# The first tile's convolution placed inside its own B branch, its LayerNorm among the second tile's gates, whole-tile transfers of x and y, and arena waits kept per byte

**Trace summary.** The page is one execution under the profiler, slowest core; times in us unless marked ns, Lnnn a source line. Parts: engine busy times, 40 slices in busy tenths (PEclk is TensorE's granted clock), DMA queues, the critical chain, the costliest instruction groups (busy, mean ns, idle before and its releaser), DMA issues.

```text
span 2790.2 us, 40119 instructions; the slowest of 8 cores (2777.8 to 2790.2 us)
## 1 busy us (share of the span) xinstructions
PE 2671.1 (96%) x13424; PEld 1270.4 (46%) x13424; DVE 995.7 (36%) x1529; ACT 885.3 (32%) x1491; POOL 1105.4 (40%) x1240
## 2 busy tenths in 40 slices
PE   6797999979999999999999999999999999999998
PEld 2353444434544444444544444444454444444443
DVE  2445112541335123544253321464324421254123
ACT  3333222522234223422232413541223422253112
POOL 3111443634443433723343434461335344356323
PEclk9898999999999999999999999999999999999999
DMA  9454656274769564465757956445666864626543
GB/s 175 94 80 68 89 70 84 32 107 67 102 103 227 77 112 61 64 98 84 104 84 154 178 91 89 64 61 93 93 95 108 182 99 73 91 32 91 80 71 76
DMA packets 222872, 265.33 MB, mean 95 GB/s; under 512 B 20432, under 2 KB 205776, under 8 KB 220624
## 3 DMA queue, kind: packets, MB, share of 16 engines
q0 software_dynamic: 190544, 202.39, 51.9%
q1 hardware_dynamic: 32128, 60.39, 7.9%
HBM read 439.67 MB, written 17.04 MB: 164 GB/s over the span
## 4 chain that ended last, share of the span: by engine, by line
PE 88%; DMA 3%; DVE 2%; SPq 2%; issue 2%; POOL 2%; ACT 1%; DVEq 0%; POOLq 0%; ACTq 0%
PE bank L529 83%; PE bank L773 2%; PE bank L432 2%; DMA ring<-ev_w_in 1%; DMA arena<-convw 1%; POOL arena L999 1%; SPq L701 1%; DVE arena L739 1%; DVE arena L991 1%; PE bank L808 0%; DMA h<-x 0%; PE bank L985 0%; SPq L837 0%; DVE xnT L435 0%; ACT junk L407 0%
## 5 line engine op out<-in xcount | busy, mean ns | idle before, releaser
L529 PE MATMUL bank<-xnT,ring 128*128 128x512 bf16 x5888 | 1316.4, 384 | 47.9 <-ACT arena L577 14.8
L529 PE MATMUL bank<-ring,arena 128*128 128x512 bf16 x5120 | 1127.8, 380 | 19.1 <-DVE arena L842 19.1
L551 DVE TENSOR_TENSOR h<-bank,h 128x512 f32<-128x512 f32 x640 | 441.4, 691 | 1348.5 <-PE bank L529 1297.7
L529 PEld LDWEIGHTS bank<-xnT,ring 128*128 128x128 bf16 x5888 | 579.0, 99 | 749.6 <-issue 89.3
L529 PEld LDWEIGHTS bank<-ring,arena 128*128 128x128 bf16 x5120 | 498.6, 98 | 607.4 <-issue 26.1
L579 POOL TENSOR_TENSOR arena<-arena 128x512 bf16<-128x512 f32 x512 | 551.1, 1082 | 326.7 <-ACT arena L577 325.3
L577 ACT ACTIVATE arena<-bank 128x512 f32<-128x512 f32 x512 | 304.0, 597 | 1010.9 <-PE bank L529 951.1
L349 POOL DMA_DIRECT2D ring<-w x128 | 116.8, 914 | 447.2 <-PE bank L529 442.2
L407 ACT ACTIVATE junk<-h 128x1024 bf16<-128x1024 f32 x136 | 143.2, 1053 | 194.8 <-DVE h L551 188.4
L409 POOL TENSOR_SCALAR st<-st 128x1 f32<-128x1 f32 x160 | 35.7, 223 | 410.5 <-ACT junk L407 408.6
L435 DVE TENSOR_TENSOR xnT<-bank,sm 128x1024 bf16<-128x1024 bf16 x128 | 155.1, 1217 | 73.1 <-PE bank L432 56.1
(11 more groups left out here) (74 smaller groups left out, 1019.2 us busy)
## 6 DMA issues: line engine op xcount, KB each, us to landing
ring<-w POOLq DMA_DIRECT2D x128, 1024.0 KB, 12.9
arena<-convw POOLq DMA_DIRECT2D x16, 1152.0 KB, 11.4
h<-x SPq DMA_DIRECT2D x128, 128.0 KB, 5.0
ring<-od_w_in POOLq DMA_DIRECT2D x16, 1024.0 KB, 11.9
y<-arena SPq DMA_DIRECT2D x128, 128.0 KB, 3.8
ring<-ev_w_in POOLq DMA_DIRECT2D x13, 1024.0 KB, 17.4
arena<-x SPq DMA_DIRECT2D x96, 128.0 KB, 6.4
ring<-ev_w_out POOLq DMA_DIRECT2D x8, 1024.0 KB, 13.4
```

Source lines behind the costliest of these rows:

```text
L529: r = e.matmul(banks[b][:], lhsT=lhs(kc), rhs=rhs(kc), start=start and n == 0, stop=stop and n == len(kcs) - 1)
L551: op("dve", lambda e: e.tensor_tensor(out=h[:, tb, d * 512:(d + 1) * 512], in0=banks[b][:], in1=h[:, tb, d * 512:(d + 1) * 512], op=ALU.ad ...
```

**Timings so far.**

| what | value |
|---|---|
| median of 3 runs | 2791.69 us (2791.42 to 2791.89) |
| profiled execution, its time | 2792.06 us |
| its span, slowest core (core 5) | 2790.2 us |
| TensorE busy | 2671.1 us, 96% of the span |
| VectorE, ScalarE, GpSimd busy | 995.7, 885.3, 1105.4 us |
| TensorE busy, 0 to 200 us and 200 to 300 us | 154.99 and 80.89 us |
| granted clock there | 0.93 and 0.90 of full speed |
| mean busy share of the 16 DMA engines, 0 to 35 and 35 to 70 us | 1.16 and 1.11 |
| TensorE busy, 600 to 700 us | 85.21 us |
| chain of waits: one weight load at the start | 32.22 us, from 8.78 us |

**Task.**

```python
# layer 0
z = rms_norm(h) @ w_in          # 2560 columns: a_val, a_gate, b_gate, c_gate, b_val (512 each)
a = a_val * sigmoid(a_gate)
a = causal_depthwise_conv(a, conv_a_w) + conv_a_b        # 31 taps
a = silu(layer_norm(a, ln_a_g, ln_a_b))
bo = b_gate * causal_depthwise_conv(c_gate * b_val, conv_b_w)   # 3 taps
h = h + concat(a, bo) @ w_out
h = h + relu(rms_norm(h) @ w1) ** 2 @ w2
# layer 1
u, v = split(gelu(rms_norm(h) @ w_in + b_in))
y = u * (lower_triangular(w_s) @ layer_norm(v) + b_s)    # inside chunks of 128 positions
h = h + y @ w_out
h = h + relu(rms_norm(h) @ w1) ** 2 @ w2
y = rms_norm(h)
```

**Modification.** Arena: a piece waits for the last users of the bytes that it takes, and no longer for the users of pieces that were dead before them; a dead piece that is overlapped in part is cut to what is left. Loads of x and stores of y are one transfer for a block instead of four. In the start, the first weight quarters are issued one x block at a time. The first tile's convolution for channel groups 0 and 1 moves into its own B branch, the rest and its LayerNorm into the second tile's GLU; the moves to X are called from outside. The first output-projection groups begin with seven of their eight parts. The normalization of v goes from GpSimd to VectorE. Transposes behind a normalization come one block later. Lines of the old order of the two mixers are left out of the last part below.

```diff
-        merged = dict(self.base.get(name, {}))
+        merged = {}
...
-                deps = dict(self.base.get(other, {}))
+                deps = {}
...
                     add(s, p)
-            if not (lo <= a and b <= hi):
+                left += [(c, d, deps) for c, d in ((a, min(b, lo)), (max(a, hi), b)) if c < d]
+            else:
                 left.append((a, b, deps))
...
-        stages = [[place(f"stage{v}{i}", o + 4096 * i, 1024) for i in range(4)] for v, o in ((0, 81152), (1, CW))]
+        stages = [[place(f"stage{v}{i}", o + 4096 * i, 1024) for i in range(4)] for v, o in ((0, 64768), (1, CW))]
...
-        def rows(base, mt, tb, s):
+        def rows(base, mt, tb):
...
-            return base[r0:r0 + 128, :].rearrange("(n s) d -> s n d", s=4)[s]
+            return base[r0:r0 + 128, :].rearrange("(n s) d -> s n d", s=4)
...
-            op("sp", lambda e, s: e.dma_start(out=h[32 * s:32 * s + 32, tb, :], in_=rows(x, mt, tb, s)),
-               [], h_keys(tb), dma=f"x{tb}", n=4)
-
-        def load_stage(mt, tb):
+            op("sp", lambda e: e.dma_start(out=h[:, tb, :], in_=rows(x, mt, tb)), [], h_keys(tb), dma=f"x{tb}")
+
+        def load_stage(mt, tb, after=()):
...
-            op("sp", lambda e, s: e.dma_start(out=stages[v][k][32 * s:32 * s + 32, :], in_=rows(x, mt, tb, s)),
-               [], [(f"stage{v}{k}",)], dma=f"st{k}", n=4)
+            op("sp", lambda e: e.dma_start(out=stages[v][k], in_=rows(x, mt, tb)), after, [(f"stage{v}{k}",)], dma=f"st{k}")
...
-                if tb >= 2:
-                    nm.tr(tb - 2)
+                if tb >= 3:
+                    nm.tr(tb - 3)
...
-                for tb in (NTB - 2, NTB - 1):
+                for tb in range(NTB - 3, NTB):
...
-                        gated(self.sgt[1], self.sva[1], m, hf, AF.Sigmoid, half_cols(aP[:, m], hf), [("aP", m, hf)])
+                        bs = fm_group(self.sgt[1], m, hf)
+                        gate_mul(AF.Sigmoid, bs, fm_group(self.sva[1], m, hf), half_cols(aP[:, m], hf), [("aP", m, hf)])
...
-                        elif m % 2 == 1:
-                            self.to_x(m // 2)
...
+                keys = lambda tb: [(k, m, tb // 4) for k in (self.kA, self.kB) for m in range(4)]
+                early = {}
+                for tb in range(2):
+                    for d in range(2):
+                        early[tb, d] = next_bank()
+                        tm_part(early[tb, d], p2[d][1], lhs(tb), keys(tb)[:7], range(7), True, False)
...
-                        add_to_h(tm_group(p2[d][1], lhs(tb), [(k, m, tb // 4) for k in (self.kA, self.kB) for m in range(4)]),
-                                 tb, d)
+                        if tb < 2:
+                            b = early[tb, d]
+                            tm_part(b, p2[d][1], lhs(tb), keys(tb), [7], False, True)
+                        else:
+                            b = tm_group(p2[d][1], lhs(tb), keys(tb))
+                        add_to_h(b, tb, d)
...
-
-                def two(tb):
-                    for t in (tb, tb + 1):
-                        nm.tr(t)
-                        nm.xn(t + 4)
-                self.b_cv(3, 1, lambda: two(0))
-                two(2)
+                for t in (0, 1):
+                    nm.tr(t)
+                bs = fm_group(self.sc[1], 3, 1)
+                for t in (2, 3):
+                    nm.tr(t)
+                bv = fm_group(self.sbv[1], 3, 1)
+                self.cv_mul(3, 1, bs, bv)
...
+                    nm.xn(t)
...
-
-                def mul(hf):
-                    self.b_mul(3, hf, bg[hf])
-                    held_banks.discard(bg[hf])
-                return [lambda: self.b_taps(3), lambda: mul(0), lambda: mul(1)]
+                return [lambda: self.b_taps(3), lambda: self.b_mul(3, 0, bg[0]), lambda: self.b_mul(3, 1, bg[1]),
+                        lambda: held_banks.difference_update(bg)]
...
-                self.glu()
+                self.glu({5: [lambda: self.to_x(0)], 7: [lambda: self.to_x(1)]})
...
-                for n, fn in zip((1, 2, 4), rest):
+                for n, fn in zip((1, 2, 4, 8), rest):
...
-                op("pool", lambda e: e.tensor_scalar(out=vhat[:, tb, :], in0=vbuf[vb], scalar1=col(3), scalar2=col(5),
+                op("dve", lambda e: e.tensor_scalar(out=vhat[:, tb, :], in0=vbuf[vb], scalar1=col(3), scalar2=col(5),
...
-                if tb < 2:
+                if tb < 3:
...
-        for tb in range(4):
-            load_h(0, tb)
+        load_h(0, 0)
...
-        for tb in range(4, NTB):
+        for tb in range(1, NTB):
...
+        op("pool", lambda e: e.memset(mhalf[:], -0.5), [], [("mhalf",)])
+        op("act", lambda e: e.activation(out=junk[:, 0:1], in_=mhalf[:], func=AF.Square), [("mhalf",)], [("junk",)])
+        for i in range(2):
+            issue_quarter(i, 0)
...
-        op("pool", lambda e: e.memset(mhalf[:], -0.5), [], [("mhalf",)])
-        for m in range(4):
-            issue_quarter(0, m)
-            issue_quarter(1, m)
-        issued[0] = 2
...
+                for i in range(2):
+                    issue_quarter(i, tb)
+        issued[0] = 2
...
         pend += [start_step(tb, nm) for tb in range(4, 9)]
         m0, m1 = Mixer0(0), Mixer0(1)
         m0.weights()
...
+        pre = Pre(1)
+        m0.glu({2: [lambda: pre.load(0, [("aP", 2, 0)]), lambda: pre.load(1)],
+                5: [lambda: m0.to_x(0)], 7: [lambda: m0.to_x(1)]})
         prologue_spatial()
...
+        for tb in (2, 3):
             pre.load(tb)
...
+        m0.b_branch(0)
+        for tb in (0, 1):
             pre.stat(tb)
+        m0.b_branch(1)
+        for tb in (0, 1):
+            pre.xn(tb)
+            pre.load(tb + 4)
+        prologue_bias()
+        m0.conv(0, 0)
+        m0.conv(0, 1)
+        load_cw(0, 2)
+        m0.b_branch(2)
+        for tb in (2, 3, 4, 5):
+            pre.stat(tb)
+        for tb in (2, 3):
+            pre.xn(tb)
+            pre.load(tb + 4)
+        m0.conv(1, 0)
+        m0.conv(1, 1)
+        load_cw(0, 3)
+        m0.stat_mm(0)
         m0.save_halo()
+        for tb in (6, 7):
+            pre.stat(tb)
         rest = m0.last_b(pre)
...
         m1.weights(m0)
...
+        m1.glu({0: [rest[0], lambda: m0.stat_mm(1), lambda: m0.conv(2, 0)], 1: rest[1:] + [lambda: m0.conv(2, 1)],
+                2: [lambda: m0.conv(3, 0)], 3: [lambda: m0.conv(3, 1), lambda: m0.stat_mm(2)],
+                5: [lambda: m0.stat_mm(3), m0.ln_var], 6: [m0.ln_rstd, lambda: m0.norm_silu(0)],
+                7: [lambda: m0.norm_silu(1)]})
         m1.free_glu()
         m1.b_halo(0)
         m1.b_cv(0, 0)
...
+        m0.norm_silu(2)
         m1.b_cv(0, 1)
+        m0.norm_silu(3)
+        m0.to_mix()
+        for pr in range(2):
+            m1.to_x(pr)
         m1.b_taps(0)
         m1.b_gates(0)
...
+        for m in range(1, 3):
+            m1.b_branch(m)
+        m1.b_halo(3)
+        m1.b_cv(3, 0)
+        m1.b_cv(3, 1)
+        for m in range(4):
+            m0.reorder(m, 0, "dve")
+        m1.b_taps(3)
+        m1.b_gates(3)
         m1.free_in()
         m1.save_halo()
...
+        for m in range(4):
+            m0.reorder(m, 1, "dve")
         for mt in range(n_mt):
             m0.out()
             more = mt + 1 < n_mt
```

More of the change, by code:

```diff
@@ L485, in __init__, with load @@
                 self.xb = {}
-            def load(self, tb):
-                load_stage(self.mt, tb)
+            def load(self, tb, after=()):
+                load_stage(self.mt, tb, after)
             def stat(self, tb):
@@ L511, in final @@
                    h_keys(tb) + [("st", cols[tb]), ("fing",)], [(f"obuf{ob}",)])
-                op("sp", lambda e, s: e.dma_start(out=rows(y, mt, tb, s), in_=obuf[ob][32 * s:32 * s + 32, :]),
-                   [(f"obuf{ob}",)], [], dma=f"o{ob}", n=4)
+                op("sp", lambda e: e.dma_start(out=rows(y, mt, tb), in_=obuf[ob]), [(f"obuf{ob}",)], [], dma=f"o{ob}")
                 if mt + 1 < n_mt:
@@ L608, in build_program, with gate_mul @@
         sg_ctr = [0]
[L610 to L614, removed]
+        def gate_mul(func, bs, bv, out, okeys):
             k = sg_ctr[0] % 2
@@ L721, in b_halo, with b_cv, cv_mul @@
                        [("halo_c", m)], [(ck, "halo")])
-            def b_cv(self, m, hf, between=None):
+            def b_cv(self, m, hf):
+                bs = fm_group(self.sc[1], m, hf)
+                self.cv_mul(m, hf, bs, fm_group(self.sbv[1], m, hf))
+            def cv_mul(self, m, hf, bs, bv):
                 cg, ck = self.cgP, self.kG
-                gated(self.sc[1], self.sbv[1], m, hf, AF.Copy, half_cols(cg[:, :, 1:257], hf), [(ck, hf)], between)
+                gate_mul(AF.Copy, bs, bv, half_cols(cg[:, :, 1:257], hf), [(ck, hf)])
                 if hf == 1:
@@ L1088, in build_program @@
         m0.weights()
-        m0.glu()
+        pre = Pre(1)
+        m0.glu({2: [lambda: pre.load(0, [("aP", 2, 0)]), lambda: pre.load(1)],
```

(33 more changed lines are left out.)

**Outcome.** The kernel now needs 5.5% more time.

The changed kernel takes 2944.78 us (median of 4 runs, 2943.2 to 2946.07) against 2791.56 us for the kernel before in the same session (4 runs): a ratio of 1.055, 95% interval 1.0532 to 1.0568, 153 us slower. The profiled execution took 2943.56 us, with a span of 2942.0 us on its slowest core.

A forecast was written before the change was run, and what follows sets the result against it. TensorE, busy for 96% of the span, was taken to bound the kernel, with about 120 us idle to win. Gains of 18 + 10 + 3 + 14 + 10 + 8 = 63 us, less 3, gave 2732 us, range 2704 to 2766.

The forecast's parts named there:

- all new waits together: Stage buffers sharing bytes with aP and the rearranged queues: 3 us given back from the 63 us of gains.
- The way to the other side: First tiles' mixer: convolution waits for X or weights, aP stalls ScalarE and VectorE; some 80 us new waits, 2810 us.
- 14.8 us wait before a relu: Behind 300 us, first tile's second MLP: tracking only last users removes rbuf's inherited wait for a weight load; 14 us.
- 19.1 us wait for the reorder: First tiles' mixer: earlier LayerNorm lets transfer and half the reorder finish under the second tile's B branch; 18 us back.
- 11.7 us wait for a ScalarE gate: First tiles' mixer: earlier convolution fills TensorE's gap behind the second tile's x load; 10 us back.
- The spatial stage: TensorE loses 16.2 us to VectorE, which waits for GpSimd; moving the 3785 ns normalization to VectorE returns 10 us.
- The start: First 70 us, bound by transfers: splitting weight loads among the x tiles buys only about 3 us.
- the long weight load: At the start: it releases the first gate matmul, and the 14.4 us wait lies under it.
- Waits of 7.6 and 5.1 us: Later transposes, bank release after eight groups and early output-projection parts return about 8 us of these and similar waits.

**Why the prediction was wrong.**

I forecast 2732 us, 60 us faster; the kernel took 2944.8 us, 153 us slower.

- **The step that failed: the transfers were never priced.** The sum has no term for moving x and y in one transfer for a block instead of four, neither gain nor cost, and puts all new waits together at 3 us. The main cause of the slowdown is that form: the access pattern `s n d` has 4 as its slowest dimension, so each block went through 4 DMA engines instead of 16. With x and y put back into quarters, the rest of the change unaltered, the kernel took 2726.7 us, 218 us less; with the one-transfer form alone put into the kernel before, it took 3012.0 us, 221 us more. With one transfer and a slowest dimension of 128 (the rows of a block in their order in memory, which leaves out the interleave of tokens) it took 2718.8 and 2724.1 us, with two transfers of slowest dimension 2 it took 3300.5 us. It could have been seen in the diff.
- The Trainium skill, "DMA: Bandwidth & Descriptors", section "Why a DMA increments its semaphore by 16 and not by 1", says that a transfer uses the largest number of engines up to 16 that divides the slowest dimension of size above 1 on both sides. This case's traces agree: closing packets for a block number 64 with four quarters, 16 with one transfer of slowest dimension 128, and 4 with one of slowest dimension 4.
- **Why it reached the end of the chain.** x and y meet at tile boundaries, where x of the next tile may only be loaded after y of this one is computed. On the chain at the first boundary a store landed after 32.6 us and a load after 26.4 us. The three output buffers filled, VectorE waited for them and then, in order, for x; TensorE lost 40.1, 41.4 and 37.2 us at the three boundaries, and 18.4 us more than before in the last 90 us. In the first 300 us it idled for 93 us instead of 64, gains of the new order included.
- **The way to the other side** named another mechanism: stage buffers that wait for `aP`, the buffer of the gated `a`, and a stalled ScalarE in the first two tiles, 2810 us. In the first 300 us TensorE's waits did grow, to 20.9 us at the longest, but behind slow x loads: with x and y in quarters the longest was 16.7 us, against 19.1 before, and the whole kernel was 64 us faster than before.
- **The other terms held in sum, not one by one, so that their sum came out is in part luck.** The change without the one-transfer form gained 64 us (from 2790.9 us for the kernel before in that session to 2726.7), against 60 forecast. What follows compares the kernel before with that one.
  - I took back 14 us of a 14.8 us wait before a relu in the first tile's second MLP. It is gone, which fits the dependence inherited from dead buffers; the arena bookkeeping was not tried alone.
  - I took back 18 us of a 19.1 us wait for the reorder of the first tile's LayerNorm result, and it is gone. I took back 10 us of an 11.7 us wait for a ScalarE gate queued behind the second tile's x: 2.9 us of it are left, but transposes now wait 8.1 us for the same gate, again behind x, so under 1 us was won.
  - The spatial stage, where TensorE waited 16.2 us for VectorE, gave back 4 us of the 10 forecast: the normalization moved off GpSimd fell from 3785 to 812 ns, yet 8 waits, 12.0 us in all, for VectorE's evictions from the banks stay.
  - The start gave back nothing of the 3 us forecast: the long weight load that I read from the chain did not hold the first gate group, which ran at 24.4 us in the kernel before and at 26.0 with quarters, and the gate groups of the second half began at 51.5 us against 50.2.
  - Waits of 7.6 and 5.1 us behind 300 us, for which I took 8 us, went entirely.
  - All of TensorE's waits together fell from 110.4 to 58.7 us, 51.7 of the 65.7 us by which the profiled span shrank. The rest fits the granted clock, whose mean on the profiled core rose from 0.982 to 0.993 as TensorE paused less; no run shows it apart.

**What to carry to other kernels.**

When transfers are merged, compare the slowest dimension of both access patterns before and after: here a merge that moved the same rows took the engines from 16 to 4 and cost 221 us on top of 2791. In a profile the sign is a count of small packets that falls by more than the number of transfers explains (here by 5,280, where 264 transfers fewer of 16 packets each explain 4,224), together with issues of 5 to 10 us on the queue while the DMA engines are half idle. Time every merged transfer at its busiest place, here the tile boundary where loads and stores meet, and not by its share of the whole: x and y are only 46 of 265 MB here (88 blocks of 512 KB).

**What the runs showed of the hardware.**

- The rate of one queue followed the slowest dimension: 8.4 MB of x and y at the first tile's end took 83.0 us, from the first issue to the end of the last one, at 4, and 159.5 us at 2, where they were cut into twice as many transfers. A 4 KB packet took 159 ns in both (median); what differed was how many were under way at once, at most 4 and at most 2.
- Transfers on few engines blocked their issuer: at slowest dimension 4 the first issues of whole blocks took about 0.6 us, and later ones 5 to 10 us once some had been queued; at slowest dimension 128 the same 16 issues took 0.34 to 0.67 us each.
- Idle time of TensorE came with a lower clock and longer work: in the stretch from 850 to 950 us the mean granted clock was 0.76, between the levels of 2.4 and 1.2 GHz, with pauses of up to 28.1 us; the first 16 matmuls of one line (L527) behind the longest took 5.66 us, the next 16 took 3.62. Over the whole span the same 13,424 matmuls were busy for 2686.5 us instead of 2671.1.
